# Column tiles for the layer norm's sums, the sample's q heads and its last-chunk products, and state additions earlier in the step, in a hybrid decoder layer on eight cores

## The chip, the cores and the metric

The kernel runs on the 8 cores of one Trainium2 chip. A core has TensorE (PE in the rows, its weight loads PEld), VectorE (DVE), ScalarE (ACT), GpSimd (POOL) and SyncE (SP), with SBUF as working memory and PSUM as the banks that TensorE writes. Work is split over the cores by sequence: each core has one prompt sequence of 2048 tokens and 16 of the 128 sample sequences with 4 tokens each (64 sample rows). No core waits for another. The metric is the time on the device, in microseconds, of the slowest core.

## The reference, cut to what matters

```
h = rmsnorm(x);  q,k,v,z_a,r,glu,z_b,g_a,g_b = split(h @ w_in)
A:  S_t = diag(alpha_t) S_(t-1) + k_t^T v_t ;  o_t = q_t S_t          (4 heads, dk 128, dv 256)
    y_a = (rmsnorm(o) * silu(z_a)) @ W_a_out
B:  u = glu_a * sigmoid(glu_g);  c = causal depthwise conv of u, width 31
    mu = mean(c);  xc = c - mu;  n = xc * rsqrt(mean(xc*xc) + eps)    (layer norm over 1024 channels)
    y_b = (silu(n * g + b) * silu(z_b)) @ W_b_out
x = x + (sigmoid(g_a) * y_a + sigmoid(g_b) * y_b) @ W_o
x = x + sigmoid(x @ W_pg) * (p @ W_pe);   y = rmsnorm(x)
```

The prompt starts from a zero state. Each sample sequence has a given state S0 (4 heads x 128 x 256), which is read, decayed, added to and written back: outputs are y, the final states and the last 30 rows of u, for prompt and sample.

## The kernel before

**Halves.** A core runs its tokens in two halves (hf 0 and 1) of 1024 prompt tokens. Half 0 also carries the 64 sample rows as a ninth, half-filled chunk (j = 8). Activations stand as channels x tokens, in blocks (BL) of 384, 352 and 352 columns in half 0 and of 512 and 512 in half 1.

**Stages of a half**, in the order of `pe_program`: V, r and the gate z; K and Q by heads; ZA; then eight steps j = 0..7, which each run the attention products of chunk j (`att`, `dS`, `o`), two column blocks of the GLU projection, and the convolution (`conv`) of channel block j - 2; then GB, the layer norm's sums ("statistics"), ZB, YB, GA, YA, WO and last PG with PE. A product of a weight block by activations goes through `fm` (8 matmuls that add up in one bank for a block of columns) or `tm` (8 matmuls for a chunk of rows and half of the output columns).

**PSUM.** `Banks` hands out seven banks in the order in which they were given back: `take` makes TensorE wait until the last reader of the bank at the head of the list is done. Two more of them are held by the outputs `o` of a step until the step after has transposed them, and in half 0, from the end of GB to the middle of GA, by the sample's output (`so`), which leaves five for ZB.

**Statistics.** Per block: 8 matmuls with a 128x128 matrix of ones over `cv` (the sum), 8 over `sq` (the sum of squares), each to a bank of its own. ScalarE copies the mean; VectorE makes the variance; ScalarE does Ln and Exp to `rstdb`. Then VectorE's `ln(i)` subtracts and scales 24 blocks (16 in half 1) into four buffers FT; ScalarE's `silu_ln` empties them; its `zb` Silu, in turn with these, empties the banks of ZB; VectorE multiplies the two. YB waits for the last of these products.

**Sample's q.** In half 0 `sample_q(q)` multiplies the padded q of sequence q (`qpad`) by its state (`S0b`): 4 matmuls of 256 columns, one per head, with 64-column weights (128 deep); one such group follows each of the 16 rounds of ZB and YB.

**Sample's states.** In half 1 the 16 states are updated one after the other through one buffer S0f (512 KB, read) and one buffer Sout (512 KB, written). TensorE runs `sample_dS(q)` (4 matmuls, two banks); VectorE runs `s_out(q)`, which waits for the load of S0f, multiplies by the decay, adds the product, gives the two banks back and builds the operand `kdpad` of the next; SP runs `next_s(q)`, which stores Sout and loads S0f for q + 1. The tables S_KQ, S_ZA, S_U, S_GB ... name the place of each; S_U puts 6, 7, 8 and 9 into the steps j = 1, 3, 5 and 7.

**SP's order in a step of half 1.** SP waits for u of channel block c (`v_u`), stores it (`u_d`), waits for the landing, loads it back as shifted rows (`rep`, 4 DMAs; used by `conv` two steps later), and only behind these, in c = 1, 3, 5 and 7, comes `next_s`:

```
                load_rep(hf, c)
                if hf and c in S_U:
                    next_s(S_U[c])
```

Lines of the profile: L292 is `fm`, L301 `tm`, L364 `conv`, L374 `sample_q`, L383 `sample_dS`, L472 `att`, L477 `dS`, L496 and L497 `o`, L536 and L538 the statistics, L623 PE; on VectorE L905 is `s_out`, L981 the prompt state S, L994 `ur`, L1038 and L1040 `ln`.

Of the kernel before, what the change touches and what calls it, by code (L numbers as in the profile page):

```python
# [11 lines left out]
D = 1024  # L12
# [59 lines left out]
def build_program(known):  # L72
# [134 lines left out]
    qpad = over(rT0, 55936, "qpad", [128, 4, 1024], BF16, 64128)  # L207
# [60 lines left out]

    def slab_free(hf, name):
# [13 lines left out]
    def pe_program(pe):  # L283
# [86 lines left out]
        def sample_q(q):  # L370

            pe.wait_ge(*e_s0b[q % 8].ge(q))
            for hd in range(4):
                ins = pe.matmul(so[hd // 2][64 * (hd % 2):64 * (hd % 2) + 64, 0:256], lhsT=qpad[:, hd, q * 64:q * 64 + 64],  # L374
                                rhs=S0b[q % 8][:, hd * 256:(hd + 1) * 256], start=False, stop=(q == 15))
# [15 lines left out]
        for hf in H:  # L391
# [72 lines left out]
            for j in range(8):  # L464
# [16 lines left out]
                ps.give(("dS", hf, j, 1), v_S, hf, j)  # L481
                if j % 2 == 0:
# [23 lines left out]
                if hf and j in S_U:  # L506
                    sample_dS(S_U[j])
# [23 lines left out]
            for b, (c0, n) in enumerate(BL[hf]):  # L531
                pm, pq = ps.take(pe, "mean", hf, b), ps.take(pe, "msq", hf, b)
# [7 lines left out]
                ps.give(("mean", hf, b), a_mean, hf, b)  # L540
                ps.give(("msq", hf, b), v_var, hf, b)
            for c in (4, 5, 6):
                gb(c)
            if hf == 0:
# [4 lines left out]
                for hd in range(4):  # L549
                    pe.matmul(so[hd // 2][64 * (hd % 2):64 * (hd % 2) + 64, 0:256], lhsT=attm_s[:, hd * 64:(hd + 1) * 64],  # L550
                              rhs=vt_s[:, hd * 256:(hd + 1) * 256], start=True, stop=False)
                pe.wait_ge(*v_qp.ge(3))
            for c in range(8):
# [4 lines left out]
                if hf == 0:  # L558
                    sample_q(c)
                elif c in S_ZB:  # L560
# [3 lines left out]
            for c in range(8):  # L564
# [4 lines left out]
                if hf == 0:  # L569
                    sample_q(8 + c)  # L570
                elif c in S_WB:
# [32 lines left out]
            for j in range(nch):  # L604
# [3 lines left out]
                tm("wo", g_wo, (hf, 1, j), "WO1", mT, v_wo, hf, 1, j)  # L608
            pe.wait_ge(*slab_in(hf, "PG0"))
# [4 lines left out]
            for j in range(nch):  # L614
                pe.wait_ge(*v_x1.ge(hf, j))
                tm("pg", g_pg, (hf, 0, j), "PG0", x1T, a_pg, hf, 0, j)
# [11 lines left out]
    def act_program(act):  # L628
# [63 lines left out]
        for hf in H:  # L692
# [136 lines left out]
            for j in range(nch):  # L829
                for h in range(2):  # L830
# [4 lines left out]
                    A(out=FT[k % 4][0:TS(j), :], in_=ps.of("pg", hf, h, j)[0:TS(j), :], func=AF.Tanh, scale=0.5).then_inc(*a_pg.up(hf, h, j))  # L835
# [6 lines left out]
    def dve_program(dve):  # L842
# [23 lines left out]
        for hf in H:  # L866
# [78 lines left out]
            if hf == 0:  # L945
                dve.wait_ge(*o_qz.ge())
                for hd in range(4):
                    dve.wait_ge(*v_qt.ge(0, hd, nb - 1))
                    for i in range(4):
                        ins = dve.tensor_copy(out=qpad[:, hd, 16 * i:16 * i + 976:65], in_=qt[:, hd, 1024 + 16 * i:1040 + 16 * i])  # L950
# [18 lines left out]
            for j in range(8):  # L969
# [13 lines left out]
                ins.then_inc(*v_S.up(hf, j))  # L983
                if j:
# [15 lines left out]
                if hf and j in S_U:  # L1000
                    s_out(S_U[j])

            build_wc(7)
            if hf == 0:
                dve.wait_ge(*g_att.ge(0, "s"))
                TT(out=attm_s[:].rearrange("p (h t) -> p h t", h=4), in0=ps.of("satt")[0:64, 0:256].rearrange("p (h t) -> p h t", h=4),
                   in1=mask_s.unsqueeze(1).broadcast_to([64, 4, 64]), op=ALU.mult).then_inc(*v_attm.up(0, "s"))
# [10 lines left out]
            for b, (c0, n) in enumerate(BL[hf]):  # L1018
# [5 lines left out]
                TT(out=FT[0][:, 0:n], in0=meanb[:, c0:c0 + n], in1=meanb[:, c0:c0 + n], op=ALU.mult).then_inc(*v_msq.up(hf, b))  # L1024
                dve.wait_ge(*v_msq.ge(hf, b))
                STT(out=rstdb[:, c0:c0 + n], in0=ps.of("msq", hf, b)[:, 0:n], scalar=1.0 / D, in1=FT[0][:, 0:n], op0=ALU.mult, op1=ALU.subtract).then_inc(*v_var.up(hf, b))

            def ln(i):
# [3 lines left out]
                if i < nb:  # L1032
                    dve.wait_ge(*a_rs.ge(hf, b))
                if i == 0:
                    dve.wait_ge(*v_var.ge(hf, nb - 1))
# [28 lines left out]
            if hf == 0:  # L1064
                dve.wait_ge(*g_on.ge(0, "s"))
                for i in range(2):
                    for e in range(2):
                        ins = STT(out=za[:, 2 * e + i::4, 1024:1088], in0=PT[:, i:4:2, 64 * e:64 * e + 64], scalar=ggla[:, i:i + 1], in1=za[:, 2 * e + i::4, 1024:1088],
                                  op0=ALU.mult, op1=ALU.mult)
# [21 lines left out]
            for j in range(nch):  # L1091
                if j in (0, 2, 6):
                    dve.wait_ge(*xt_in(hf, XG[j]))
                for h in range(2):
                    dve.wait_ge(*g_wo.ge(hf, h, j))
                    STT(out=xt[j][0:TS(j), h * 512:(h + 1) * 512], in0=ps.of("wo", hf, h, j)[0:TS(j), :], scalar=0.5, in1=xt[j][0:TS(j), h * 512:(h + 1) * 512],  # L1096
# [345 lines left out]
```

## Time and profile before

| | us |
|---|---|
| median of 3 runs | 947.08 (946.34 to 947.96) |
| the profiled execution | 946.14 |
| span of its slowest core (core 3) | 945.0 (all cores: 931.2 to 945.0) |
| TensorE busy | 894.6 (95%) |
| VectorE / ScalarE / GpSimd busy | 468.5 / 377.0 / 132.3 |
| on the chain that ended last | PE 82%, DMA 9%, DVE 4% |
| DMA | 128.76 MB, mean 136 GB/s |

The span runs from the first to the last instruction of the core; 1.1 us of the execution's own time lie around it. The median of the runs is 0.9 us above the profiled execution. Times of rows count from the start of the span. A TensorE row's "us" is the union of its matmuls with the modelled end of the last, so the difference of two starts is the better measure.

### The profile page before, as it was taken

How to read it: one execution, taken by the hardware profiler on the slowest of the kernel's cores; microseconds unless marked ns; L12 is line 12 of the kernel's file. 1: busy time of each engine (PE TensorE's matmuls, PEld its weight loads, DVE VectorE, ACT ScalarE, POOL GpSimd, SP SyncE). 2: the span in 40 equal slices, each digit the busy share in tenths (PEclk: the TensorE clock that was granted, in tenths of full speed). 3: DMA queues.
4: the chain of work that ended last, by engine and by line, in shares of the span. 5: the costliest groups of instructions: out<-in, count | busy, mean ns of one | idle time of the engine just before them, and what ended most of it. 6: DMA issues, size and time to landing. Idle time of an engine off the chain costs nothing.

```text
span 945.0 us, 17706 instructions; the slowest of 8 cores (931.2 to 945.0 us)
## 1 busy us (share of the span) xinstructions
PE 894.6 (95%) x6229; PEld 482.9 (51%) x6229; DVE 468.5 (50%) x837; ACT 377.0 (40%) x758; POOL 132.3 (14%) x196
## 2 busy tenths in 40 slices
PE   1998999999999999999999999999998999999995
PEld 0455666665565556664444454454543444444542
DVE  3444604544528432664584273365552673245468
ACT  1542245545438504342355523354442650110244
POOL 2140001101020101110173000011010000000035
PEclk9998999999999999999999999999999999999998
DMA  9879155788776496958526548777776339873003
GB/s 197 191 111 174 31 105 105 147 157 165 140 108 97 79 208 113 237 118 196 87 93 155 89 125 178 159 171 179 186 181 139 89 134 190 212 134 89 1 23 156
DMA packets 46597, 128.76 MB, mean 136 GB/s; under 512 B 13151, under 2 KB 16496, under 8 KB 40368
## 3 DMA queue, kind: packets, MB, share of 16 engines
q0 software_dynamic: 11552, 57.29, 36.5%
q1 hardware_dynamic: 34960, 70.33, 26.8%
q8 instruction: 53, 0.87, 0.4%
q14 instruction: 32, 0.26, 0.1%
HBM read 161.58 MB, written 25.02 MB: 197 GB/s over the span
## 4 chain that ended last, share of the span: by engine, by line
PE 82%; DMA 9%; DVE 4%; issue 2%; POOL 1%; ACT 1%; SPq 0%; DVEq 0%; ACTq 0%; POOLq 0%
PE ps L292 47%; PE ps L301 18%; PE ps L364 6%; DMA S0f<-sgla 5%; PE pst L315 2%; DMA slab<-wslab 2%; DMA wpe<-wpe 2%; PE ps L623 2%; PE ps L341 1%; DVE Sout L905 1%; PE ps L536 1%; PE ps L538 1%; PE ps L383 1%; DMA rep<-u_d 1%; PE ps L326 1%
## 5 line engine op out<-in xcount | busy, mean ns | idle before, releaser
L292 PE MATMUL ps<-hA,slab 128*128 128x384 bf16 (+1 forms) x1472 | 244.0, 324 | 3.6 <-ACT sg L741 3.6
L292 PE MATMUL ps<-hB,slab 128*128 128x512 bf16 (+2 forms) x1088 | 229.9, 368 | 5.5 <-DVE Sout L905 5.5
L292 PEld LDWEIGHTS ps<-hA,slab 128*128 128x128 bf16 x1472 | 142.0, 98 | 95.7 <-issue 10.5
L292 PEld LDWEIGHTS ps<-hB,slab 128*128 128x128 bf16 x1088 | 104.6, 98 | 119.5 <-issue 10.9
L1128 POOL DMA_DIRECT2D slab<-wslab x48 | 28.6, 598 | 398.4 <-PE ps L292 333.2
L301 PE MATMUL ps<-slab,mT 128*128 128x512 bf16 (+1 forms) x272 | 61.3, 379 | 3.2 <-DVE mT L1084 3.2
L364 PE MATMUL ps<-rep,wc 128*32 128x512 bf16 (+1 forms) x1024 | 60.5, 389 | 3.9 <-DMA rep<-u_d 3.9
L301 PE MATMUL ps<-slab,x1T 128*128 128x512 bf16 (+1 forms) x272 | 62.2, 379 | 0.0
L1132 POOL TENSOR_SCALAR small<-small 128x1 f32<-128x1 f32 (+3 forms) x51 | 23.7, 465 | 249.3 <-ACT on L752 158.8
L292 PE MATMUL ps<-za,slab 128*128 128x512 bf16 (+2 forms) x320 | 58.3, 342 | 0.0
L905 DVE SCALAR_TENSOR_TENSOR Sout<-S0f,Ebl,ps 128x256 f32<-128x256 f32 x64 | 26.5, 476 | 60.3 <-DMA S0f<-sgla 43.0
L815 ACT ACTIVATE gT<-ps 128x352 bf16<-128x352 f32 (+2 forms) x40 | 20.8, 522 | 75.3 <-PE ps L292 72.8
L364 PEld LDWEIGHTS ps<-rep,wc 128*32 128x32 bf16 (+1 forms) x1024 | 28.0, 98 | 34.2 <-issue 11.6
L681 ACT ACTIVATE x1b<-xt 128x1024 bf16<-128x1024 f32 (+1 forms) x17 | 18.0, 1057 | 66.4 <-DVE xt L1096 66.4
L292 PEld LDWEIGHTS ps<-za,slab 128*128 128x128 bf16 x320 | 31.1, 98 | 25.3
L301 PE MATMUL ps<-slab,hA 128*128 128x512 bf16 (+1 forms) x144 | 35.8, 394 | 7.9 <-DMA slab<-wslab 7.9
L301 PEld LDWEIGHTS ps<-slab,mT 128*128 128x128 bf16 (+1 forms) x272 | 26.0, 99 | 32.5 <-issue 4.3
L301 PEld LDWEIGHTS ps<-slab,x1T 128*128 128x128 bf16 (+1 forms) x272 | 26.4, 99 | 31.4 <-issue 0.8
L1061 DVE SCALAR_TENSOR_TENSOR mT<-gT,ps 128x352 bf16<-128x352 bf16 (+2 forms) x40 | 23.5, 593 | 37.7 <-PE ps L292 37.7
L961 DVE SCALAR_TENSOR_TENSOR za<-pst,vec,za 128x512 bf16<-128x512 bf16 x32 | 22.6, 747 | 39.4 <-PE pst L315 39.4
L1096 DVE SCALAR_TENSOR_TENSOR xt<-ps,xt 128x512 f32<-128x512 f32 (+1 forms) x34 | 23.5, 691 | 36.0 <-PE ps L301 36.0
L973 DVE TENSOR_TENSOR attm<-ps,cstb 128x512 bf16<-128x512 f32 x16 | 11.0, 686 | 57.0 <-PE ps L472 57.0
(155 smaller groups left out, 1164.2 us busy)
## 6 DMA issues: line engine op xcount, KB each, us to landing
slab<-wslab POOLq DMA_DIRECT2D x48, 1024.0 KB, 11.7
rep<-u_d SPq DMA_DIRECT2D x48, 257.8 KB, 4.5
xt<-x_p SPq DMA_DIRECT2D x16, 512.0 KB, 7.9
S0f<-sgla SPq DMA_DIRECT2D x16, 512.0 KB, 9.0
gss<-Sout SPq DMA_DIRECT2D x16, 512.0 KB, 7.7
y_p<-xt SPq DMA_DIRECT2D x15, 512.0 KB, 2.7
rep<-u_d SPq DMA_DIRECT2D x16, 257.5 KB, 5.8
xa<-x_p SPq DMA_DIRECT2D x8, 512.0 KB, 19.7
```

The source lines that it names most:

```text
L292: ins = pe.matmul(p[:, 0:n], lhsT=sl[:, k * 512 + off:k * 512 + off + 128], rhs=src[:, k, c0:c0 + n], start=(k == 0), stop=(k == 7))
L301: ins = pe.matmul(p[0:TS(j), 0:512], lhsT=src[:, k, col(j)], rhs=sl[:, k * 512:(k + 1) * 512], start=(k == 0), stop=(k == 7))
L315: ins = pe.transpose(out=PT[:, k, 0:rows], in_=src[0:rows, k * 128:(k + 1) * 128], identity=ident_b[0:rows, 0:rows])
L364: ins = pe.matmul(p[32 * i:32 * i + 32, 0:n], lhsT=w[0:rows, i * 8 + q, :], rhs=src, start=(q == 0), stop=(q == 7))
L623: ins = pe.matmul(p[0:TS(j), 0:512], lhsT=pT[:, k, col(j)], rhs=wpe[:, k, h * 512:(h + 1) * 512], start=(k == 0), stop=(k == 1))
L815: A(out=gT[:, c, c0:c0 + n], in_=ps.of("ga", hf, c, b)[:, 0:n], func=AF.Tanh, scale=0.5).then_inc(*a_ga.up(hf, c, b))
L905: ins = STT(out=Sout[:, hd * 256:(hd + 1) * 256], in0=S0f[:, hd * 256:(hd + 1) * 256], scalar=Ebl[:, hd, 8 + q:9 + q], in1=ps.of("sdS", q, ...
L961: ins = STT(out=za[:, c::2, col(j)], in0=PT[:, c::2, :], scalar=ggla[:, c:c + 1], in1=za[:, c::2, col(j)], op0=ALU.mult, op1=ALU.mult)
L1061: STT(out=mT[:, c, c0:c0 + n], in0=gT[:, c, c0:c0 + n], scalar=1.0, in1=ps.of("yb", hf, c, b)[:, 0:n], op0=ALU.add, op1=ALU.mult).then_inc ...
L1096: STT(out=xt[j][0:TS(j), h * 512:(h + 1) * 512], in0=ps.of("wo", hf, h, j)[0:TS(j), :], scalar=0.5, in1=xt[j][0:TS(j), h * 512:(h + 1) * 512],
L1128: pool.dma_start(out=slabs[g % NB][:], in_=wslab[n]).then_inc(*e_slab[g % NB].up(hf, SLABS[n]))
L1132: pool.tensor_scalar(out=dst, in0=src, scalar1=n * EPS, scalar2=None, op0=ALU.add).then_inc(*s_v.up(*event))
```

## The change

- **Statistics**: ones are 64 columns wide; sum and sum of squares of a block alternate matmul by matmul on two column tiles, and share one bank (partitions 0 to 63 and 64 to 127). ScalarE therefore copies the mean twice (to either half of the partitions) and runs Exp twice; the variance stands in FT buffers, and VectorE's first `ln` waits for the last Exp of all blocks, not the first of its own.
- **Sample's q**: 32-column weights, four heads on four column tiles; eight sequences share a bank. Four sequences run behind one another, at ZB's rounds 3 and 7 and YB's rounds 3 and 6. `qpad` is half as large, and so is its memset on GpSimd. The sample's own attention product and mask, and the product with z_a, follow the new layout (16 small operations on VectorE for 4 before).
- **Last chunk (j = 8) of WO, PG and PE** in half 0: the two halves of the output columns alternate on two column tiles, in one bank, through a new function `both`.
- **Steps of half 1**: `sample_dS` moves from the end of the step to right behind `dS`, and `s_out` on VectorE from the end of the step to right behind the addition to S. SP's program is as before.

```diff
+        def both(g, sig_, a, b, src, n, freed, *fevent):
+            p = ps.take(pe, g, 0, 0, 8)
+            for k in range(n):
+                for h, sl in ((0, a), (1, b)):
+                    ins = pe.matmul(p[64 * h:64 * h + 64, 0:512], lhsT=src[:, k, 1024:1088], rhs=sl(k), start=(k == 0), stop=(k == n - 1))
...
             for hd in range(4):
-                ins = pe.matmul(so[hd // 2][64 * (hd % 2):64 * (hd % 2) + 64, 0:256], lhsT=qpad[:, hd, q * 64:q * 64 + 64],
+                ins = pe.matmul(so[q // 8][32 * hd:32 * hd + 32, 0:256], lhsT=qpad[:, hd, q * 32:q * 32 + 32],
...
                 ps.give(("dS", hf, j, 1), v_S, hf, j)
+                if hf and j in S_U:
+                    sample_dS(S_U[j])
...
                 if j >= 2:
                     conv(hf, j - 2)
-                if hf and j in S_U:
-                    sample_dS(S_U[j])
...
-                for c in range(8):
-                    pe.matmul(pm[:, 0:n], lhsT=ones_b, rhs=cv[:, c, c0:c0 + n], start=(c == 0), stop=(c == 7))
-                for c in range(8):
-                    ins = pe.matmul(pq[:, 0:n], lhsT=ones_b, rhs=sq[:, c, c0:c0 + n], start=(c == 0), stop=(c == 7))
+                    pe.matmul(p[0:64, 0:n], lhsT=ones_b[:, 0:64], rhs=cv[:, c, c0:c0 + n], start=(c == 0), stop=(c == 7))
+                    ins = pe.matmul(p[64:128, 0:n], lhsT=ones_b[:, 0:64], rhs=sq[:, c, c0:c0 + n], start=(c == 0), stop=(c == 7))
...
-                if hf == 0:
-                    sample_q(c)
+                if hf == 0 and c in (3, 7):
+                    for q in range(c - 3, c + 1):
+                        sample_q(q)
...
+                for i in range(2):
+                    ins = A(out=meanb[64 * i:64 * i + 64, c0:c0 + n], in_=ps.of("stat", hf, b)[0:64, 0:n], func=AF.Copy, scale=1.0 / D)
...
+                for i in range(2):
+                    ins = A(out=rstdb[64 * i:64 * i + 64, c0:c0 + n], in_=f, func=AF.Exp, scale=-0.5)
...
                 ins.then_inc(*v_S.up(hf, j))
+                if hf and j in S_U:
+                    s_out(S_U[j])
...
-                if hf and j in S_U:
-                    s_out(S_U[j])
...
                 if i == 0:
-                    dve.wait_ge(*v_var.ge(hf, nb - 1))
+                    dve.wait_ge(*a_rs.ge(hf, nb - 1))
```

VectorE in the steps 3 and 4 of half 1, before (attm is the masked attention, za the product with the transposed output, wc the weights of `conv`, ur and uf the GLU's result):

```order
L973 TENSOR_TENSOR attm_113<-ps,cstb 128x512
L981 SCALAR_TENSOR_TENSOR S<-S,Ebl,ps 128x256 x4
L961 SCALAR_TENSOR_TENSOR za<-pst,vec,za 128x4x128 x2
L967 SCALAR_TENSOR_TENSOR wc_114<-cstb,vec 128x1024
L994 SCALAR_TENSOR_TENSOR ur_109<-sg_110,ps 128x512
L994 SCALAR_TENSOR_TENSOR ur_109<-sg_111,ps 128x512
L999 SCALAR_TENSOR_TENSOR uf<-sg_111,ps 128x32
L905 SCALAR_TENSOR_TENSOR Sout<-S0f,Ebl,ps 128x256 x4
L897 TENSOR_SCALAR kdpad<-kdec_s,cst 64x512
L973 TENSOR_TENSOR attm_112<-ps,cstb 128x512
```

And now:

```order
L1004 TENSOR_TENSOR attm_113<-ps,cstb 128x512
L1012 SCALAR_TENSOR_TENSOR S<-S,Ebl,ps 128x256 x4
L935 SCALAR_TENSOR_TENSOR Sout<-S0f,Ebl,ps 128x256 x4
L927 TENSOR_SCALAR kdpad<-kdec_s,cst 64x512
L992 SCALAR_TENSOR_TENSOR za<-pst,vec,za 128x4x128 x2
L998 SCALAR_TENSOR_TENSOR wc_114<-cstb,vec 128x1024
L1027 SCALAR_TENSOR_TENSOR ur_109<-sg_110,ps 128x512
L1027 SCALAR_TENSOR_TENSOR ur_109<-sg_111,ps 128x512
L1032 SCALAR_TENSOR_TENSOR uf<-sg_111,ps 128x32
```

The state addition Sout has passed za, wc, ur and uf. TensorE in step 3, before, from the end of `conv` of step 2 (rep) to the next step:

```order
L364 MATMUL ps<-rep_104,wc_114 32x512 x64
L472 MATMUL ps<-qt,kt 128x128 x4
L477 MATMUL ps<-vt,kdec 128x256 x4
L292 MATMUL ps<-hB,slab_55 128x512 x16
L315 MATMUL pst<-cstb,on_116 128x128 x8
L496 MATMUL ps<-Sb_51,qt 128x256
...
L292 MATMUL ps<-hB,slab_55 128x512 x16
L364 MATMUL ps<-rep_105,wc_115 32x512 x64
L383 MATMUL ps<-vt_s,kdpad 128x256 x4
L472 MATMUL ps<-qt,kt 128x128 x4
```

And now:

```order
L381 MATMUL ps<-rep_104,wc_114 32x512 x64
L489 MATMUL ps<-qt,kt 128x128 x4
L494 MATMUL ps<-vt,kdec 128x256 x4
L400 MATMUL ps<-vt_s,kdpad 128x256 x4
L296 MATMUL ps<-hB,slab_55 128x512 x16
L332 MATMUL pst<-cstb,on_116 128x128 x8
L515 MATMUL ps<-Sb_51,qt 128x256
```

The sample's product (kdpad) has passed two GLU blocks, the outputs `o` and `conv`. By `Banks`' list its two banks are now taken again in the same step: the first by the second bank of `o`, the other by the GLU block behind it. Both takes wait for `v_so`, which `s_out` of the same step signals.

## Rows read from the trace of the kernel before

**Rows 1.** The page's first line.

```profile
span 945.0 us, 17706 instructions; the slowest of 8 cores (931.2 to 945.0 us)
```

**Rows 2.** TensorE's waits, whole span: waiter, releaser, us in total, times, longest.

```profile
PE ps L292 <- DVE Sout L905: 5.5, 5, 1.7
```

**Rows 3.** The chain that ended last, in order of time: start us, us, what.

```profile
272.73 1.30 PE ps L536 x8
...
280.10 11.06 PE ps L292 x72
291.50 3.79 PE ps L292 x24
295.63 3.79 PE ps L292 x24
...
495.75 3.57 PE ps L301 x16
...
500.18 3.55 PE ps L326 x16
...
735.62 1.73 PE ps L536 x8
```

**Rows 4.** ScalarE's timeline, 262 to 332 us: start, us, instruction, [idle before].

```profile
286.65 0.49 ACT L767 ACTIVATE gT<-ps 128x384 bf16<-128x384 f32 x1
...
295.07 0.52 ACT L802 ACTIVATE zr<-ps 128x384 bf16<-128x384 f32 x1
```

**Rows 5.** VectorE's timeline, 262 to 332 us.

```profile
283.38 0.56 DVE L1038 TENSOR_TENSOR FT<-hB,meanb 128x384 f32<-128x384 bf16 x1 [1.39 <-ACT rstdb L790]
...
314.74 0.53 DVE L1040 TENSOR_TENSOR FT<-FT,rstdb 128x352 f32<-128x352 f32 x1
```

**Rows 6.** TensorE's timeline, 618 to 728 us.

```profile
641.37 0.27 PE L496 MATMUL ps<-Sb,qt 128*128 128x256 bf16 x1
...
645.79 3.66 PE L364 MATMUL ps<-rep,wc 128*32 128x512 bf16 x64
649.39 0.61 PE L383 MATMUL ps<-vt_s,kdpad 64*128 64x256 bf16 x4
...
668.41 0.27 PE L496 MATMUL ps<-Sb,qt 128*128 128x256 bf16 x1
...
722.62 5.34 PE L364 MATMUL ps<-rep,wc 128*32 128x512 bf16 x64 [3.92 <-DMA rep<-u_d]
```

**Rows 7.** VectorE's timeline, 637 to 651 us.

```profile
637.98 1.65 DVE L981 SCALAR_TENSOR_TENSOR S<-S,Ebl,ps 128x256 f32<-128x256 f32 x4
...
650.11 1.66 DVE L905 SCALAR_TENSOR_TENSOR Sout<-S0f,Ebl,ps 128x256 f32<-128x256 f32 x4 [3.35 <-PE ps L383]
```

**Rows 8.** SP's timeline, 632 to 647 us.

```profile
632.62 1.72 SPq L1252 DMA_DIRECT2D rep<-u_d  x4
...
634.86 0.43 SPq L1264 DMA_DIRECT2D S0f<-sgla  x1
...
646.73 0.34 SPq L1287 DMA_DIRECT2D u_d<-ur  x1
```

**Rows 9.** DMA issues at 634, 660 and 646 us: xcount, KB each, us to landing.

```profile
S0f<-sgla SPq DMA_DIRECT2D x1, 512.0 KB, 8.5
...
S0f<-sgla SPq DMA_DIRECT2D x1, 512.0 KB, 8.9
...
u_d<-ur SPq DMA_DIRECT2D x1, 256.0 KB, 11.9
```

**Rows 10.** TensorE's timeline of core 6, 716 to 728 us.

```profile
720.85 3.67 PE L364 MATMUL ps<-rep,wc 128*32 128x512 bf16 x64 [3.03 <-DMA rep<-u_d]
```

**Rows 11.** Busy time by stretch, core 3: us, busy by engine, granted clock, DMA share, GB/s.

```profile
722.60:728.00 5.40, 5.38 (x65) 2.53 (x66) 0.43 (x1) 0.69 (x1) 0.00 (x0) 0.68 0.97 179
```

**Rows 12.** The chain from 50 to 92 us.

```profile
58.91 3.53 POOL qpad L1164
...
63.27 17.28 DMA wpe<-wpe
```

More of the change, by code:

```diff
@@ L267, in build_program, with rows @@
     H = (0, 1)
+    def rows(g, hf, h, j):
+        return ps.of(g, 0, 0, 8)[64 * h:64 * h + 64, :] if j == 8 else ps.of(g, hf, h, j)[:, :]
     def slab_free(hf, name):
@@ L303, in tm, with halves_of @@
             ps.give((g,) + ev, freed, *fevent)
+        def both(g, sig_, a, b, src, n, freed, *fevent):
[3 more added lines that the diff above has]
+                    ins = pe.matmul(p[64 * h:64 * h + 64, 0:512], lhsT=src[:, k, 1024:1088], rhs=sl(k), start=(k == 0), stop=(k == n - 1))
+                    if k == n - 1:
+                        ins.then_inc(*sig_.up(0, h, 8))
+            ps.give((g, 0, 0, 8), freed, *fevent)
+        def halves_of(name):
+            return [lambda k, t=slab(0, f"{name}{h}"): t[:, k * 512:(k + 1) * 512] for h in range(2)]
         pt_free = []
@@ L531, in pe_program @@
             for b, (c0, n) in enumerate(BL[hf]):
-                pm, pq = ps.take(pe, "mean", hf, b), ps.take(pe, "msq", hf, b)
+                p = ps.take(pe, "stat", hf, b)
                 if b == 0:
@@ L548, in pe_program @@
                 pe.wait_ge(*a_V.ge(0, 0, 8))
-                for hd in range(4):
-                    pe.matmul(so[hd // 2][64 * (hd % 2):64 * (hd % 2) + 64, 0:256], lhsT=attm_s[:, hd * 64:(hd + 1) * 64],
-                              rhs=vt_s[:, hd * 256:(hd + 1) * 256], start=True, stop=False)
+                for g in range(2):
+                    for hd in range(4):
+                        pe.matmul(so[g][32 * hd:32 * hd + 32, 0:256], lhsT=attm_s[:, hd * 64 + 32 * g:hd * 64 + 32 * g + 32],
+                                  rhs=vt_s[:, hd * 256:(hd + 1) * 256], start=True, stop=False)
                 pe.wait_ge(*v_qp.ge(3))
@@ L568, in pe_program @@
                     fm("yb", g_yb, (hf, c), f"WB{c // 4}", c % 4 * 128, cv, b, v_yb, hf, c, b)
-                if hf == 0:
-                    sample_q(8 + c)
-                elif c in S_WB:
+                if hf == 0 and c in (3, 6):
+                    for q in range(8, 12) if c == 3 else range(12, 16):
+                        sample_q(q)
+                if hf and c in S_WB:
                     sample_dS(S_WB[c])
@@ L603, in x1_tr @@
                 rows_tr(x1b[j % 2], 8, TS(j), g_x1, (hf, j), v_x1, hf, j)
-            for j in range(nch):
+            for j in range(8):
                 tm("wo", g_wo, (hf, 0, j), "WO0", mT, v_wo, hf, 0, j)
@@ L608, in pe_program @@
                 tm("wo", g_wo, (hf, 1, j), "WO1", mT, v_wo, hf, 1, j)
+            if hf == 0:
+                both("wo", g_wo, *halves_of("WO"), mT, 8, v_wo, 0, 1, 8)
+                x1_tr(6)
             pe.wait_ge(*slab_in(hf, "PG0"))
@@ L615, in pe_program @@
                 pe.wait_ge(*v_x1.ge(hf, j))
+                if j == 8:
+                    both("pg", g_pg, *halves_of("PG"), x1T, 8, a_pg, 0, 1, 8)
+                    both("pe", g_pe, *[lambda k, c=512 * h: wpe[:, k, c:c + 512] for h in range(2)], pT, 2, v_sg, 0, 1, 8)
+                    continue
                 tm("pg", g_pg, (hf, 0, j), "PG0", x1T, a_pg, hf, 0, j)
```

44 lines of the change are left out of this document (23 added, 21 removed).

## The prediction
> **What bounds the kernel now.** I read the page first, then TensorE's waits, the chain that ended last, and then the timelines of the stages that the diff touches. The span is 945.0 us [rows 1] and TensorE is busy in 95% of it (table above). The chain is a nearly unbroken row of TensorE's groups: it goes from one to the next without an idle step through the statistics and ZB [rows 3]. So array time taken out there is worth its full length, as long as the engine that empties the banks keeps up. TensorE's only repeated wait for another engine in the second half is for the state addition Sout: 5.5 us in five times [rows 2]. The reader is to see two things: a kernel bound by the array, and beside it a serial loop of DMA and VectorE for the sample's states that touches the array now and then.
>
> **Part by part.**
>
> *Statistics, half 0.* A block of 384 columns takes 1.30 us for the sum and as much for the squares (the row of 272.73 to 274.03, 8 x 162.5 ns) [rows 3]; blocks of 352 take 352/384 of that, 1.19. All six groups are 7.36 us. On two column tiles they should take half, 3.68, plus two changes of tile width. Such a change is seen where ZB meets `sample_q`: a round of three blocks lasts 11.06/3 = 3.69 us, and 3.79 when a change follows it [rows 3]; 0.1 each way. Gain 3.5.
>
> *Sample's q.* Two rounds with `sample_q` start 4.13 us apart (291.50, 295.63), without it 3.69: 0.44 for each of 16, 7.0 us [rows 3]. Now there are four groups of 16 matmuls of 256 columns on four tiles. `conv` has 64 matmuls of 512 columns on four tiles in 645.79 to 649.39, 3.60 us [rows 6]; a quarter of the matmuls at half the columns is 0.45, and with two changes 0.65. Four groups are 2.6, gain 4.4, half of it in ZB and half in YB.
>
> *What ZB gives back.* With both, TensorE would reach YB 3.5 + 2.2 = 5.7 us earlier. But the blocks of ZB are emptied by ScalarE in turn with `silu_ln`, which follows VectorE's `ln`. Before, the last mean, the variance and three Ln and Exp lead to the first `ln` at 283.38 [rows 5], 3.44 us behind the sums. Now the sums end 3.5 earlier, but two ScalarE copies more per block (some 0.4 each), and a first `ln` that waits for all of them, let it start at about 283.2: nothing gained. ScalarE's own queue (two table loads included) reaches the first tanh of GB 2.2 earlier than 286.65 and the first Silu of ZB, paced by VectorE, 1.4 earlier than 295.07 [rows 4]. VectorE's `ln` and product then run without a pause until 314.74 [rows 5], and five banks rotate. Walking take by take with these numbers, TensorE waits 0.5 and 0.6 at the sample's two banks and the first of ZB and 0.3 to 0.4 twice around ZB's rounds 6: YB starts 3.9 earlier, not 5.7. Bounds: 5.7 if the banks always suffice, 2.2 if VectorE's chain alone decided until the end.
>
> *YB's half of sample's q*: 2.2, nothing there waits for VectorE. *Last chunk.* PG's 16 matmuls with 64 rows take 3.57 us, as long as those of a full chunk, and with PE's four the chunk takes 500.18 - 495.75 = 4.43 [rows 3]. Halved and with its changes of width it is 2.25: gain 2.2. WO's sixteen likewise 1.75, and two changes fewer: 1.95. Together 4.1. *Statistics, half 1*: 4 x 1.73 = 6.9 [rows 3], halved with two changes: gain 3.25. There seven banks rotate, and the same walk finds no wait.
>
> *Memset of qpad.* It takes 3.53 us on the chain, in front of the load wpe, which lands 17.28 us after its issue [rows 12]. Half of it, 1.8, would go if the load followed; but the DMA engines are nearly full there, and the load queues behind a weight slab. I take 0.4 (0 to 1.8). The 12 small operations more on VectorE fall into idle time before YA: 0 (up to 1).
>
> *State additions moved up.* This is the term that decides. In step 3 VectorE ends S at 637.98 + 1.65 = 639.6 and would now run `s_out(7)` at once [rows 7]. Its S0f is issued at 634.86 and lands 8.5 later, at 643.4 [rows 8, 9]. Before, `s_out` stood behind at 650.11 and found it there. The load can't come sooner: SP issues it behind `rep`, which waits for the landing of u of step 1, and u is even 0.5 later, as `sample_dS` (0.54) now stands ahead of it [rows 6]. So `s_out` runs at 644.1 and gives its banks back at 645.8. The second bank of `o` is one of them: `o` of step 3, at 641.37 before [rows 6], starts at about 645.9, 4.5 late, and TensorE stands still for some 5 us, as the step began 1.4 sooner.
>
> From there the delay feeds itself. From `o` it goes on: 5.36 to the issue of u (641.37 to 646.73) [rows 6, 8], 11.9 to its landing [rows 9], 0.1 + 2.24 through `rep` to the issue of the next S0f (632.62 to 634.86) [rows 8], 8.9 to its landing [rows 9], 0.2 + 1.66 for `s_out` and 0.1 to the next `o`: 30.4 us. Before, two steps took 668.41 - 641.37 = 27.04 [rows 6]. So step 5 is 4.5 + 3.4 late and step 7 11.2. The waits for Sout at the starts of steps 2, 4 and 6 (some 1.4 each) are gone in this, as the loop sets the time. `conv` of block 7 waits for `rep` before (3.92) [rows 6]; that path starts from the late u of step 7 and keeps the 11.2.
>
> *The clock.* The wait of 3.92 us is followed by a stretch with a granted clock of 0.68, partly at 1.2 GHz [rows 11], and its `conv` takes 5.34 instead of 3.66 [rows 6]; on core 6 a wait of 3.03 leaves `conv` at 3.67 [rows 10]. Three new waits of 4 to 5 us come ahead of `o` and the GLU, which the loop runs through: I take 1.5 each, 4.5 (0 to 8.5, the upper end being a low stretch twice as long).
>
> *Sum.* -3.9 - 2.2 - 4.1 - 3.25 - 0.4 = -13.85; +11.2 + 4.5 = +15.7. Together +1.9 on the profiled execution's 946.1: 948.0. The median of the runs stands 0.9 above that execution: **949.0**.
>
> **Two rules weighed.** In rows, four column tiles give `conv` 3.60/64 = 56 ns per matmul of 512 columns against 1.73/8 = 216 for one [rows 3, 6], almost fourfold. The Trainium skill, "TensorE: Matmul & The Clock Gate", section on the measured speedup of packing, has 2.38 for three column tiles, about 0.8 of the ideal; by that the packed work of 13 us would last 3.4 more and the sum be 952.4. The trace speaks for the full factor here. "TensorEngine Tiling (Array Packing)" of the Trainium skill, section PSUM Bottleneck, says that tiling speeds up the matmuls and not the emptying of PSUM. By that rule the sums' gain is lost to `ln`; the trace agrees in ZB (the 1.8 above), and I make of it the third rival.
>
> **The rivals.**
> 1. *The state loop holds TensorE, but the clock stays up.* For it: 3.03 us on core 6 without a loss. Against: waits of 4 to 5 us are longer than the one that did lose. 949.0 - 4.5 = **944.5**: a little faster than before.
> 2. *The loop doesn't hold TensorE*, because S0f or u lands sooner or the banks suffice; then the move does what a shorter wait for Sout promises, 4.1 of the 5.5 us [rows 2]. For it: u and S0f share the DMA engines with slabs whose times shift. Against: S0f lands 3.8 us after S, and all four places take the second bank of `o` from `s_out`. 947.1 - 13.85 - 4.1 = **929**.
> 3. *Emptying the banks decides in ZB in both halves*: YB gains 2.2 instead of 3.9, half 1 loses 1.0 of its 3.25: 949.0 + 2.7 = **951.7**.
> 4. *Low clock twice as long at each of the three waits*, +4: **953**. For it: the loop lengthens itself. Against: the rows show one such stretch in this stage, of which one `conv` lost 1.7.
>
> **How the numbers follow.** Forecast 0.50 (946 to 952), rival 1 0.20 (942 to 947), rival 2 0.07, rival 3 0.10, rival 4 0.13. About 0.2%, 1.9 us, is what a measurement of this kernel tells from no change; so faster is below 945.2, slower above 949.0. Faster: rival 2 and two thirds of rival 1, 0.21. Slower: half of the forecast, 3 and 4, 0.48. Within: 0.31. The range 943 to 954 leaves out rival 2, the low end of rival 1 and the high tail of 4.
>
> **What would show it.** Right: `s_out` of steps 3, 5 and 7 with idle time released by the load of S0f; TensorE's waits for Sout of 4 to 5 us at L515 in these steps and none at the starts of 2, 4 and 6; steps 3 to 7 longer by some 11 us and the granted clock down there; sums in 3.7 and 3.5 us; ZB with waits for ScalarE of under 1 us. Wrong: if S0f is no releaser of `s_out`, if `o` doesn't wait, or if the alternating matmuls of the sums start 160 to 216 ns apart instead of half that, the sum falls.

## The result

The changed kernel takes 945.16 us (median of 20 runs) beside 948.61 us (20 runs too) for the one before. The ratio, of runs on the same chips, is 0.9968, 95% interval 0.9952 to 0.9983, so 3.0 us (1.6 to 4.6) faster. The forecast was 949.0, 1.9 slower than the 947.08 known then. The sign was wrong. The forecast was a small difference between two large terms, and both exist: the column tiles gain 10.7 to 12.8 us, the state additions moved up cost 8.8.

Page of the changed kernel, first line, busiest engine and the chain that ended last:

```profile
span 947.4 us, 17671 instructions; the slowest of 8 cores (934.8 to 947.4 us)
...
PE 881.3 (93%) x6180; PEld 478.5 (51%) x6233; DVE 469.5 (50%) x850; ACT 383.2 (40%) x768; POOL 131.2 (14%) x196
...
PE 67%; DMA 21%; DVE 4%; issue 3%; SPq 2%; ACT 1%; POOL 1%; DVEq 0%; ACTq 0%; POOLq 0%
PE ps L296 37%; PE ps L305 17%; DMA S0f<-sgla 9%; DMA u_d<-ur 6%; PE ps L381 3%; DMA wpe<-wpe 2%; DMA slab<-wslab 2%; PE pst L332 2%; DMA reps<-e_d 2%; PE ps L648 1%; DVE Sout L935 1%; PE ps L358 1%; SPq L1284 1%; PE ps L343 1%; PE ps L553 1%
```

TensorE is 13.3 us less busy (894.6 before) and the span isn't shorter. On the chain TensorE fell from 82% to 67% and DMA rose from 9% to 21%; the loads of S0f and the stores of u alone are 15%. A loop of transfers has taken part of the chain in the steps of half 1. This one execution (948.6 us) is among the slowest of its twenty, and the profiled one of before (946.1) is quicker than most of its own. On profiled executions alone the change would look slower: 1.3 us by the mean span of the cores, 2.4 by the slowest core.

TensorE's waits, core 3, the core whose rows stand ahead of the prediction (waiter, releaser, us in total, times, longest):

```profile
PE ps L515 <- DVE Sout L935: 10.1, 3, 5.3
...
PE ps L296 <- DVE Sout L935: 3.7, 2, 2.5
```

L515 is `o`. The wait for Sout was 5.5 us in five times [rows 2]; now 10.1 stand at `o` alone, 5.3 of them in step 3, and 3.7 remain, 1.2 of them in step 0 and 2.5 in YB. Step 3 on VectorE, on SyncE and on TensorE (start, us, instruction, idle time and what ended it):

```profile
627.78 1.65 DVE L1012 SCALAR_TENSOR_TENSOR S<-S,Ebl,ps 128x256 f32<-128x256 f32 x4
635.62 1.65 DVE L935 SCALAR_TENSOR_TENSOR Sout<-S0f,Ebl,ps 128x256 f32<-128x256 f32 x4 [6.19 <-DMA S0f<-sgla]
```

```profile
628.10 0.43 SPq L1296 DMA_DIRECT2D S0f<-sgla  x1
...
636.02 1.74 SPq L1284 DMA_DIRECT2D rep<-u_d  x4
644.39 0.34 SPq L1319 DMA_DIRECT2D u_d<-ur  x1
```

```profile
637.63 0.37 PE L515 MATMUL ps<-Sb,qt 128*128 128x256 bf16 x1 [5.31 <-DVE Sout L935]
```

S is done at 629.4; the load of S0f was issued at 628.10, and VectorE stands still for 6.19 us behind S until it lands. `o` starts 0.4 after Sout ends. This is the picture that the prediction drew for step 3 (against [rows 6 to 8]); it had VectorE wait 4.5 us there, from 639.6 to 644.1.

Where the time goes, by the starts of the same TensorE groups in the two profiled executions, mean of the eight cores, changed minus before, in us (the forecast of each in brackets):

| stage | change within it |
|---|---|
| start of the program to the first sum (-0.4) | +1.9 |
| sums of half 0 (-3.5) | -3.6 |
| ZB, YB, GA (-2.6) | -1.4 |
| WO, last chunk (-1.95) | -1.9 |
| PG and PE, last chunk (-2.2) | -2.2 |
| half 1 up to its first `o` | +0.1 |
| first to last `o` of half 1 (+15.7 with the next two rows) | +10.4 |
| last `o` to `conv` of block 7 | -0.9 |
| to the sums of half 1 | -0.4 |
| sums of half 1 (-3.25) | -3.3 |
| from there to the end | +2.6 |

The first and the last row aren't the change's own: kernels with the same code up to there came to the end of the steps of half 0 between 1.7 us earlier and 1.7 later than the profiled execution of before, and the kernel before itself, profiled once more (experiment 8), took 1.5 longer in the last row. So the 0.4 us forecast for the smaller memset, a part of the first row, can't be told from this scatter.

### The profile page after: what moved, and what is told of

It reads as the page before. It is cut to its first block, busy times and chain, and to the rows that moved or that the text cites. A ratio compares the mean times of both kernels' runs of the same rounds, so it can differ in the third digit from the quotient of the medians.

```text
span 947.4 us, 17671 instructions; the slowest of 8 cores (934.8 to 947.4 us)
## 1 busy us (share of the span) xinstructions
PE 881.3 (93%) x6180; PEld 478.5 (51%) x6233; DVE 469.5 (50%) x850; ACT 383.2 (40%) x768; POOL 131.2 (14%) x196
## 4 chain that ended last, share of the span: by engine, by line
PE 67%; DMA 21%; DVE 4%; issue 3%; SPq 2%; ACT 1%; POOL 1%; DVEq 0%; ACTq 0%; POOLq 0%
PE ps L296 37%; PE ps L305 17%; DMA S0f<-sgla 9%; DMA u_d<-ur 6%; PE ps L381 3%; DMA wpe<-wpe 2%; DMA slab<-wslab 2%; PE pst L332 2%; DMA reps<-e_d 2%; PE ps L648 1%; DVE Sout L935 1%; PE ps L358 1%; SPq L1284 1%; PE ps L343 1%; PE ps L553 1%
## 5 line engine op out<-in xcount | busy, mean ns | idle before, releaser
L296 PE MATMUL ps<-hA,slab 128*128 128x352 bf16 (+2 forms) x1469 | 243.2, 323 | 4.7 <-ACT sg L766 3.6
L296 PE MATMUL ps<-hB,slab 128*128 128x512 bf16 (+2 forms) x1064 | 227.6, 370 | 5.5 <-DVE Sout L935 3.3
L296 PE MATMUL ps<-za,slab 128*128 128x352 bf16 (+2 forms) x317 | 59.8, 348 | 2.7 <-DVE Sout L935 2.5
L305 PE MATMUL ps<-slab,mT 128*128 128x512 bf16 x248 | 56.9, 379 | 3.8 <-DVE mT L1116 3.4
L305 PE MATMUL ps<-slab,x1T 128*128 128x512 bf16 x250 | 58.0, 379 | 0.3
L845 ACT ACTIVATE gT<-ps 128x352 bf16<-128x352 f32 (+2 forms) x40 | 20.7, 521 | 84.4 <-PE ps L296 80.8
L1027 DVE SCALAR_TENSOR_TENSOR ur<-sg,ps 128x352 bf16<-128x352 bf16 (+2 forms) x40 | 23.7, 593 | 34.5 <-PE ps L296 33.4
L305 PEld LDWEIGHTS ps<-slab,mT 128*128 128x128 bf16 x256 | 24.4, 98 | 30.7 <-issue 3.8
```

Source lines behind the costliest of these rows:

```text
L296: ins = pe.matmul(p[:, 0:n], lhsT=sl[:, k * 512 + off:k * 512 + off + 128], rhs=src[:, k, c0:c0 + n], start=(k == 0), stop=(k == 7))
L845: A(out=gT[:, c, c0:c0 + n], in_=ps.of("ga", hf, c, b)[:, 0:n], func=AF.Tanh, scale=0.5).then_inc(*a_ga.up(hf, c, b))
L1027: STT(out=ur[j % 2][:, c0:c0 + n], in0=sg[k % 2][:, 0:n], scalar=1.0, in1=p[:, 0:n], op0=ALU.add, op1=ALU.mult).then_inc(*v_u.up(hf, j, b))
```

## The experiments

Ratios are to the kernel before on the same chip, with the 95% interval. `S_U` holds the steps 1, 3, 5, 7.

**1. The move taken back.**

```diff
-                if hf and j in S_U:        (TensorE: behind dS; VectorE: behind S)
-                    sample_dS(S_U[j]) / s_out(S_U[j])
+                if hf and j in S_U:        (TensorE: behind conv; VectorE: behind uf)
+                    sample_dS(S_U[j]) / s_out(S_U[j])
```

> The changed kernel with the state additions put back to the end of the step on TensorE and VectorE; all column tiles stay. Theory A (the move costs what the loop of loads costs it, the column tiles give what the stages showed): TensorE's times at the stages of the changed kernel against before gave -3.6 for the sums of half 0, -1.4 up to GA, -4.1 for the last chunk, -3.3 for the sums of half 1, together -12.4 on the mean of the cores; so 12 us faster than before (10 to 14), 9 us faster than the changed kernel, no wait at `o`. Rival B (the array time taken out is mostly given back to the loads of half 1 wherever the state additions stand): 4 to 7 us faster than before, with more waits for Sout in the steps and in YB.

936.3 us, 0.9865 (0.9839 to 0.9892): 12.8 faster than before, 9.8 faster than the changed kernel by the two ratios. Once more, on another chip:

> The kernel without the move once more, beside the last one on the same chip: 0.9865 of before within 0.003, and 4 to 6 us slower than the kernel with the load between u and rep.

It was 935.3, 0.9887 (0.9864 to 0.9911), 10.7 faster, and 6.7 slower than experiment 4 beside it. TensorE's waits, core 3:

```profile
PE ps L296 <- DVE Sout L935: 5.3, 5, 1.6
...
PE ps L381 <- DMA rep<-u_d: 2.5, 1, 2.5
```

No wait at `o`, the old 5.3 in five times are back, and Theory A holds. Rival B falls: the array time is nearly all kept once the steps don't wait.

**2. The move alone**, on the kernel before.

> The kernel before with only the state additions moved up. Theory A: the waits ahead of `o` in steps 3, 5 and 7 come (about 3, 2 and 3 us, less than in the changed kernel, whose step begins earlier against its load; the loop's period of 28 to 30 us remains), the low clock with them; TensorE is 8 to 11 us later at the end of step 7, and the kernel 7 to 11 us slower than before. Rival B (the move itself costs little and the changed kernel loses its gain elsewhere): within 3 us of before.

959.4 us, 1.0093 (1.0067 to 1.0119): 8.8 slower. Core 3:

```profile
PE ps L498 <- DVE Sout L905: 10.2, 3, 5.9
...
PE ps L292 <- DVE Sout L905: 3.0, 1, 3.0
```

The same 10 us at `o` as in the changed kernel. The waits aren't less than in the changed kernel, as Theory A had expected, but the same (5.3, 1.9 and 1.9 us in steps 3, 5 and 7 on the mean of the cores, against 5.3, 1.9 and 1.8). So the earlier start of the step through the column tiles plays no part. The parts add up: -11.7 (mean of both measures of experiment 1) + 8.8 = -2.9, measured -3.0.

**3. The load ahead of u.** SyncE's program in half 1:

```diff
             for c in range(8):
+                if hf and c in S_U:
+                    next_s(S_U[c])
                 sp.wait_ge(*v_u.ge(hf, c, nb - 1))
...
                 load_rep(hf, c)
-                if hf and c in S_U:
-                    next_s(S_U[c])
```

> The changed kernel with the store of Sout and the load of S0f put ahead of the wait for u of the same step in SyncE's program. Theory A (the late load is what holds `o`): S0f is issued some 20 us earlier in steps 1, 3 and 5, has landed when S is done, the waits for Sout ahead of `o` and those at the starts of steps 2, 4 and 6 are gone, no low clock in the steps; 15 to 19 us faster than before. Rival C (the DMA engines are the limit there: store and load now share them with u and rep, and `conv` waits for rep instead): 8 to 12 us faster than before, with 3 us or more of waits for rep. Rival B: 4 to 7 us faster.

935.6 us, 0.9861 (0.9831 to 0.9890): 13.2 faster, between what A and C expected. Step 7 began 2.8 us earlier than with the move taken back (mean of the cores, counted from the first attention product of half 1), with no wait at `o` and no low clock there. But u of steps 3, 5 and 7 landed 12.8 us after its issue on the mean of the cores (9.1, 9.5 and 8.9 in the changed kernel), and its rep that much later:

```profile
708.36 6.30 PE L381 MATMUL ps<-rep,wc 128*32 128x512 bf16 x64 [5.12 <-DMA rep<-u_d]
```

`conv` of block 7 waits 5.12 us and then takes 6.30 where 3.66 is the full clock's. On the mean of the cores the wait is 4.6 us. Rival C named the right place, not the whole size.

**4. The load between u and its rep.** The store of u goes first, then Sout and S0f, and only then SyncE waits for u to land. In step 7 the order stays.

```diff
+                if hf and c in (1, 3, 5):
+                    next_s(S_U[c])
                 load_rep(hf, c)
-                if hf and c in S_U:
+                if hf and c == 7:
                     next_s(S_U[c])
```

> The changed kernel with the store of Sout and the load of S0f in steps 1, 3 and 5 put behind the issue of u and ahead of the wait for its landing; in step 7 they stay behind rep. Theory A with what the earlier load showed (steps 3.0 us shorter than without the move, then conv(7) waiting 5 us for rep, since u of the odd steps landed 12.8 us after its issue, behind the load): now u goes first, so it lands in 9 to 10, S0f lands 12 to 14 us after its issue, just before S is done (14.3 us after the issue of u on core 3), no waits at `o`; conv(7) still waits 2 to 4. 14 to 17 us faster than before, 1 to 3 faster than with the load ahead of u. Rival G (S0f lands too late by 1 to 3 us in each of three steps): waits at `o` of 1 to 3 us, time as with the load ahead of u or 2 us slower.

928.2 us, 0.9812 (0.9788 to 0.9836): 17.8 faster than before. Once more:

> The changed kernel with the load of S0f between the issue of u and rep, once more on another chip: 0.981 of before within 0.003, so 16 to 20 us faster than before. Theory A; the rival is that the first measure was a lucky chip, and it comes out with the kernel without the move (0.9865).

It was 927.6, 0.9816 (0.9794 to 0.9839). This is the fastest kernel of the study, 14.8 us quicker than the changed one by the ratios. SyncE in step 1 and VectorE in step 3, core 3:

```profile
614.27 0.34 SPq L1319 DMA_DIRECT2D u_d<-ur  x1
615.04 0.36 SPq L1294 DMA_DIRECT2D gss<-Sout  x1
615.45 1.79 SPq L1296 DMA_DIRECT2D S0f<-sgla  x1
626.00 1.26 SPq L1284 DMA_DIRECT2D rep<-u_d  x3
```

```profile
630.61 1.66 DVE L935 SCALAR_TENSOR_TENSOR Sout<-S0f,Ebl,ps 128x256 f32<-128x256 f32 x4 [1.97 <-DMA S0f<-sgla]
```

S0f is issued 1.2 us behind u, where it was 13 behind it. It lands 14.9 later and still holds VectorE 1.97 us and TensorE 1.1 on this core; on the mean of the cores u of step 3 is 0.5 later than with the move taken back and that of step 7 1.6 earlier. No core has a low clock in the steps. Rival G is there in a small part (a wait at `o` in step 3 of 0.5 us on the mean of the cores, none in 5 and 7), and the total is that of A. No run has this order of SyncE's program without the move, so how much of the gain over experiment 1 would come without it isn't shown; the two-step period fell from 27.05 to 26.17 us.

**5. Idle matmuls in the wait.**

```diff
-                po = [ps.take(pe, "o", hf, j, 0), ps.take(pe, "o", hf, j, 1)]
+                po = [ps.take(pe, "o", hf, j, 0)]
+                for i in range({3: 14, 5: 5, 7: 7}.get(j, 0) if hf else 0):
+                    pe.matmul(po[0][:, 0:512], lhsT=kt[:, 0, 0:128], rhs=kt[:, 0, 0:512], start=True, stop=True)
+                po.append(ps.take(pe, "o", hf, j, 1))
```

> The changed kernel with idle matmuls of 512 columns put between the takes of the two banks of `o` in steps 3, 5 and 7 of half 1 (14, 5 and 7 of them, 3.0, 1.1 and 1.5 us, shorter than the waits there, into the bank that `o` then starts anew). In the changed kernel the stretch from the second bank of `o` to the issue of u takes 6.6, 5.5 and 5.3 us on the mean of the cores, where 4.92 is the time at the full clock: 2.6 us together. Theory E (this is the idle engine's clock): the three stretches go to 4.9 to 5.1, the low granted clock in the steps disappears, and the kernel is 2 to 3 us faster than the changed one (about 8 us slower than the one without the move becomes 6). Rival F (the clock falls there for another reason, or the loop of loads takes the time back): 6.6 stays in step 3, or the stretches shrink and the time doesn't; within 1 us of the changed kernel.

938.5 us, 0.9918 (0.9892 to 0.9944), 4.7 faster than the changed kernel by the ratios. Core 0, the changed kernel and then this one, around `o` of step 3:

```profile
640.65 0.37 PE L515 MATMUL ps<-Sb,qt 128*128 128x256 bf16 x1 [4.92 <-DVE Sout L935]
...
642.31 5.00 PE L296 MATMUL ps<-hB,slab 128*128 128x512 bf16 x16
```

```profile
624.57 3.18 PE L509 MATMUL ps<-kt 128*128 128x512 bf16 x14
630.08 0.27 PE L518 MATMUL ps<-Sb,qt 128*128 128x256 bf16 x1 [2.32 <-DVE Sout L938]
...
630.95 3.62 PE L296 MATMUL ps<-hB,slab 128*128 128x512 bf16 x15
```

After 4.92 us of idling the 16 GLU matmuls take 5.00 us, after 2.32 they take 3.62. The stretches from the second bank of `o` (its third head) to the issue of u went from 6.6, 5.5 and 5.3 us to 5.5, 4.9 and 4.9 (mean of the cores). Three cores still fell to the low clock in step 3, after idle stretches of 2.2 to 2.4 us. That is 2.0 us directly, 2.4 from the first head on, and u of step 7 is issued 3.4 earlier. Theory E holds in kind and is larger in the whole than expected. What makes the rest of the 4.7 isn't traced: the changed kernel and this one ran on different chips.

**6. What set the landing of u.** Two kernels made from the one with the move taken back. The first loads only 64 of rep's 1031 columns for the blocks 2, 4 and 6, so `conv` of these blocks works on old columns. The second issues the weight slabs of the steps 1, 3 and 5 one step later (the fourth behind the steps).

```diff
+                if hf and c in (2, 4, 6):
+                    n = 64
                 src = u_d[...]                       (load_rep)
```
```diff
-                if j % 2 == 1:
-                    load_slab(at(("GB1", "ZB0", "ZB1", "WB0")[j // 2]))
+                if (j % 2 == 1) if hf == 0 else (j in (2, 4, 6)):
+                    load_slab(at(("GB1", "ZB0", "ZB1", "WB0")[(j - hf) // 2]))
+            if hf:
+                load_slab(at("WB0"))
```

> The kernel without the move (column tiles kept), whose rep of the channel blocks 2, 4 and 6 of half 1 loads 64 columns of 1031 (so the convolution of these blocks works on old rows). In it the store of u of steps 3, 5 and 7 lands 11.7, 11.0 and 10.4 us after its issue; in the changed kernel, where `o` and so u come 7 to 10 us later, 9.1, 9.5 and 8.9. Theory J (the store shares the DMA engines with the rep of the step before as long as it comes right behind it, and the late u no longer meets it; that is what cut the loop's period): without the rep u lands 8.5 to 9.5 us after its issue, and S0f of steps 3, 5 and 7 lands within 9. Rival K (the slab issued just ahead of u takes the time, rep doesn't matter): u stays at 10.4 to 11.7. The time of the kernel: within 2 us of the one without the move.

> The kernel without the move, where GpSimd issues the weight slabs of the steps 1, 3, 5 and 7 of half 1 one step later each, so that none is issued 0.3 us ahead of the store of u in the odd steps. Rival K: u of steps 3, 5 and 7 lands in 5 to 8 us, and that of the even steps later than its 7.6 to 8.8. Theory J alone: the odd ones stay at 10 to 11.7. Both can hold: then some 8 us here and 9 without rep. The time: within 2 us of the one without the move; conv(7), whose rep follows the landing of u, waits less.

DMA issues of step 3, core 3 (xcount, KB each, us to landing): with the move taken back, with the short rep, with the slab elsewhere, and in the changed kernel.

```profile
slab<-wslab POOLq DMA_DIRECT2D x1, 1024.0 KB, 11.8
...
u_d<-ur SPq DMA_DIRECT2D x1, 256.0 KB, 11.7
```

```profile
slab<-wslab POOLq DMA_DIRECT2D x1, 1024.0 KB, 9.1
u_d<-ur SPq DMA_DIRECT2D x1, 256.0 KB, 8.9
```

```profile
u_d<-ur SPq DMA_DIRECT2D x1, 256.0 KB, 6.2
```

```profile
slab<-wslab POOLq DMA_DIRECT2D x1, 1024.0 KB, 9.4
u_d<-ur SPq DMA_DIRECT2D x1, 256.0 KB, 9.3
```

On the mean of the cores u of steps 3, 5 and 7 lands in 11.7, 11.0 and 10.4 us with the move taken back, in 9.5, 8.8 and 8.5 with the short rep, and in 6.2, 6.2 and 11.0 with the slabs elsewhere (the last slab now falls into step 7). Both J and K are right, each for its share: rep costs it 1.9 to 2.2 us, the slab 5.5 and 4.8 (steps 3 and 5). In the changed kernel u comes 7 to 10 us later and meets almost none of rep: on core 3 the last rep load has landed 1.1 us before u is issued in step 3, and lands 0.8 and 0.7 us behind it in 5 and 7. There u takes 9.1, 9.5 and 8.9. Their times, 0.9855 (0.9828 to 0.9881) and 0.9878 (0.9851 to 0.9905), are those of experiment 1, as expected.

**7. Further attempts on experiment 4.** One more group of GB ahead of `conv` of block 7 (`gb(3)`, with `gb(4)` behind it), and beside it the loads of S0f for the last sequences ahead of the x loads:

```diff
             gb(2)
-            conv(hf, 7)
-            gb(3)
+            gb(3); conv(hf, 7); gb(4)          (half 1)
```
```diff
                 next_s(12)
+                next_s(13)
                 load_xt(1, 4)
                 load_xt(1, 5)
-                next_s(13)
                 sp.wait_ge(*v_z.ge(1, 7, nb - 1))
+                next_s(14)
                 load_xt(1, 0)
                 load_xt(1, 1)
-                next_s(14)
```

> As the kernel with the load between u and rep, and in half 1 one more group of GB ahead of conv(7) (gb(3)) with gb(4) behind it, TensorE and ScalarE alike: 3.5 us of work ahead of the wait for rep. Theory H (the gain of the state additions is given back at conv(7), whose rep has a fixed way from the last u): the wait for rep falls from some 4 us to under 1 and the low clock behind it goes; 3 to 5 us faster than the one without. Rival I (the time is given back further on, to the loads of S0f in YB, where TensorE waits 2 to 3 us): the wait moves there, 1 us or less.

> As the last, and the loads of S0f for sequences 14 and 15 go ahead of the pairs of x loads in SyncE's program. The load of S0f(14) takes 20 us to land behind two x loads and a slab. Theory I: it lands in under 12, the waits for Sout in YB (2 to 3 us at about 800 us, 2 us at 815 us) go, and the kernel is 2 to 4 us faster than the last one. Rival: the x loads, now later, or the slab in front hold it as before; within 1 us.

930.0 us, 0.9836 (0.9811 to 0.9861), and 930.1, 0.9842 (0.9811 to 0.9872): no better than experiment 4. Theory H failed because there was almost nothing left to take: in experiment 4 `conv` of block 7 starts 17.8 us behind the issue of u, and 17.3 is the least on any core. With `gb(3)` ahead it starts 20.7 behind, and the sums begin 2.2 us later with 3.5 us more work done. By WO 0.3 us of that lead of 1.3 is left; behind the steps the waits for Sout grew from 2.7 to 3.2 us (all on the mean of the cores). So the rival to H, that the time is given back at the loads of S0f, holds for about half a microsecond of it. For the second, the load of S0f(14), before it 20.4 us and with it:

```profile
slab<-wslab POOLq DMA_DIRECT2D x3, 1024.0 KB, 16.7
...
S0f<-sgla SPq DMA_DIRECT2D x1, 512.0 KB, 20.4
```

```profile
S0f<-sgla SPq DMA_DIRECT2D x1, 512.0 KB, 20.9
```

The x loads don't matter, and Theory I falls. What is left in front of it in both is three slabs of 1 MB, issued within 1.6 us some 9 us ahead, and the store of Sout; that the slabs hold it is argued and not shown, as no run moved them.

**8. The kernel before once more.**

> The kernel before once more, to see how its spans and stages vary from run to run and core to core: ratio 1.000 within 0.002. Theory D (the one profiled execution of before was 2.5 us quicker than its median, by the load-bound start and the waits in the steps, so the sum that ended 0.9 above it started from a wrong base): mean span of the cores 1 to 3 us above 938.6 in the runs taken together. Theory A alone: 938 to 939.

0.9997 (0.9975 to 1.0020). The mean span of the cores is 939.8 in its profiled execution and 941.6 in the median of its twelve runs, against 938.6 in the execution read for the prediction. Theory D holds: the execution read was 3.0 us quicker than this median.

## Why the prediction was wrong

**The array time: right, 1 to 3 us too large in sum.** Forecast -13.85, measured -12.8 and -10.7. Sums of half 0 -3.5 / -3.6, of half 1 -3.25 / -3.3, last chunk -4.1 / -4.1, YB's q -2.2 / -2.2 (30.8 us from YB to GA where it was 33.0). The alternating pairs of the sums start 160 ns apart in blocks of 384 (one matmul took 162.5 [rows 3]), so two tiles give the full factor 2; 16 matmuls of `sample_q` on four tiles take 0.55 us with both changes of width, where 0.65 was estimated. The Trainium skill ("TensorE: Matmul & The Clock Gate", section Measured speedup vs the span model) has 2.38 for three column tiles. The factor of about 0.8 of the ideal that the prediction estimated from it isn't what this kernel's rows show for two or for four tiles; no run here has three.

**What ZB gives back: right place, half a microsecond short.** The first `ln` starts at 284.13, 11.2 us behind the start of the sums (272.92), 0.4 more than before, where the forecast had 0.2 less. TensorE's waits from ZB to GA, core 3:

```profile
PE ps L566 <- ACT gT L792: 0.7, 1, 0.7
PE ps L296 <- ACT gT L792: 0.7, 2, 0.4
PE pst L332 <- DVE hb L879: 0.5, 1, 0.5
```

From the first sum to YB the gain is 3.4 us on core 3 instead of 3.9. The last row was missed: TensorE comes early to the transpose of `hb` in GA and waits 0.5 us. From the start of GA to the products with `za` 0.65 us are given back on core 3 (16.1 us where it was 15.4). "TensorEngine Tiling (Array Packing)" of the Trainium skill, section PSUM Bottleneck, that tiling doesn't speed up the emptying of the banks, is borne out by 1.4 us in ZB, and rival 3 (it decides in both halves) isn't: the sums of half 1 kept all their gain.

**The wait at `o`: right in kind, and in size only for step 3.** `s_out` waits for S0f, `o` for the bank, in steps 3, 5 and 7 and nowhere else, and the waits at the starts of steps 2, 4 and 6 are gone. In step 3 the wait is 5.3 us on core 3 (some 5 forecast). In steps 5 and 7, where 4 to 5 were forecast too, it is less, 1.9 and 1.8 us on the mean of the cores; core 3:

```profile
667.18 0.27 PE L515 MATMUL ps<-Sb,qt 128*128 128x256 bf16 x1 [1.80 <-DVE Sout L935]
...
696.48 0.27 PE L515 MATMUL ps<-Sb,qt 128*128 128x256 bf16 x1 [2.97 <-DVE Sout L935]
```

**The loop and the clock: the step that failed.** The move was priced at +15.7 (11.2 for the loop, 4.5 for the clock); it measured +8.8 alone, and +7.7 to +9.8 between the changed kernel and experiment 1. In the traces, changed kernel minus experiment 1, both counted from the first attention product of half 1, mean of the cores:

| event | forecast | measured |
|---|---|---|
| issue of u, step 3 | +6.0 | +7.6 |
| its landing | +6.0 | +4.9 |
| issue of u, step 5 | +10.9 | +9.5 |
| its landing | +10.9 | +8.0 |
| issue of u, step 7 | +15.7 | +10.6 |
| its landing | +15.7 | +9.1 |
| `conv` of block 7 | +15.7 | +9.3 |
| sums of half 1 | | +8.7 |

At each of the three landings a part is given back: 2.7, 1.5 and 1.5, together 5.7 us. That is the term put wrong. The prediction took the 11.9 us of u's landing [rows 9] as a constant of the loop. It was the time in the old order, where u shares the DMA engines with a slab and with the rep of the step before (experiment 6). A u that comes 6 us late on core 3 is issued when that rep has landed, and lands in 9.3. The delay thus pays part of itself back, where the prediction said that it feeds itself. `conv` of block 7 gained by the same: on core 3 it waited 3.92 us and lost 1.7 to the clock [rows 6, 11]; now it waits 0.6 at the full clock. The low clock stands at `o` of step 3 instead, 0.52 of the full one, the 1.2 GHz level:

```profile
core 3: us, PE busy (x) PEld busy (x) DVE busy (x) ACT busy (x) POOL busy (x), PEclk, DMA share, GB/s
637.00:640.50 3.50, 2.87 (x11) 1.61 (x12) 2.98 (x5) 0.85 (x5) 0.00 (x0) 0.52 0.99 212
```

The clock was the second, smaller part. From the start of `o` to the issue of u the three stretches took 7.4, 6.0 and 5.7 us on the mean of the cores, where 5.36 is the time at the full clock: 2.0, 0.6 and 0.4 us more, 3.0 against 4.5. In step 3 the wait of 4.9 to 5.6 us was followed by the low level on every core; in steps 5 and 7 waits of 0.5 to 3.2 us were followed by it only on some. Against both stands the first `o`, 5.6 us late where 4.5 was forecast. 15.7 - 5.7 - 1.5 + 1.1 = 9.6, measured 9.3 at `conv` of block 7. The sizes hold for this pair of traces. Against the second trace without the move (experiment 1, once more) the three landings give back 2.6, 1.3 and 0.8 us and `conv` of block 7 is 10.4 late, still 5.3 less than the 15.7.

**The rivals.** The clock staying up (944.5) is nearest in time and isn't what happened: the low clock came, and the loop was cheaper. That the loop doesn't hold TensorE (929) is false for the changed kernel. Experiment 4 makes S0f come nearly in time by another order in SyncE's program and reaches 928, but this agreement is in part luck: the rival added 13.85 for the column tiles and 4.1 for the move, and the runs gave 10.7 to 12.8 and 5.0 to 6.7. The low clock twice as long at each wait (953) is false: it cost 3.0 us in all.

**The base.** The given median of three runs, 947.08, stood 1.5 us below that of twenty. It doesn't touch the sign of the result, which comes from ratios on the same chips.

## What to carry to other kernels

When a serial loop of transfers takes over, don't build its period from landing times read in the old order. Look at what else is on the DMA engines at that moment, and ask whether the delay moves the transfer away from it. A program order written for an addition at the end of a step must move with it: the same move costs 9 us with the load behind rep, and together with the load put ahead of rep in SyncE's program it gains 5 to 7. Where two terms of opposite sign are each many times the result, the sign of the sum is not known, and the chances should say so.

## What was not expected of the hardware

A store of 256 KB took 11.7 us to land behind a slab and four rep loads of 258 KB, 9.5 with the rep loads cut to 16 KB and 6.2 without the slab (step 3, mean of the cores). An idle stretch of 4.9 us in front of `o` was followed by 16 matmuls in 5.00 us, one of 2.3 us behind idle matmuls by the same work in 3.62; idle matmuls put into three waits (3.0, 1.1 and 1.5 us) made a kernel 4.7 us faster that otherwise did nothing new. Two column tiles alternating matmul by matmul ran at the full factor, down to a pair every 160 ns.
